# Expert 3's gate matrix outside the ring, three pieces of vector work moved, and attention outputs computed transposed

## What was changed

1. **Attention outputs.** The softmax weights are scaled on VectorE (`job_scale`, and in step 5 for the compressed part) before they are transposed. Each output is then computed with the values as the stationary matrix, 64 columns for each of the two groups, and the transposed probabilities of two heads as the moving one, so it comes out transposed; VectorE only adds it into `o_nsaT`. The transposes of `o_nsa` and their copies by ScalarE are gone, and the rows of the branch weight are reordered on the host.
2. **Spectrum.** The short convolution of the last projection stands behind the product of spectra.
3. **Overflow table.** `places_beyond` stands behind the vector work of expert 0; that of expert 1 is unrolled.
4. **Expert 3's gate matrix** goes to five places outside the ring that are free by then, loaded during the mixer. The ring slot that it had takes expert 5's gate matrix one turn earlier.

```diff
@@ -164,7 +163,8 @@
         merge = sb("merge", NB, 2, D)
-        ctl = sb("ctl", NB, 32)
+        misc = sb("misc", 1024)
+        ctl = misc[:, 0:64].rearrange("p (b n) -> p b n", b=NB)
         small = sb("small", 512)
@@ -220,19 +219,17 @@
         kcT = unit[7][:, 192:224].rearrange("p (g n) -> p g n", g=NSA_G)
-        v_cmp = unit[7][:, 256:768].rearrange("p (h d) -> p h d", d=NSA_D)
+        v_cmp = unit[7][:, 256:768].rearrange("p (r g d) -> p r g d", g=NSA_G, d=NSA_D)
         p_cmp = unit[7][:, 768:1024].rearrange("p (b h n) -> p b h n", b=NB, n=CMP_STRIDE)
...
         probsT = hT_flat[:, 0:1024].rearrange("p (h n) -> p h n", n=P)
-        o_nsa = hT_flat[:, 1024:2048].rearrange("p (b n) -> p b n", b=NB)
-        obT = own[:, 3, :].rearrange("p (h t) -> p h t", t=T)
+        o_nsaT = hT_flat[:, 1024:2048].rearrange("p (r t) -> p r t", t=T)
...
         OUTPUTS_TURNED = 2 * (N_LEVEL + N_CHUNK) + 4
-        job_heads = lambda flat, half: flat.rearrange("p (g r d) -> p g r d", g=NSA_G, r=NSA_R)[:, :, 2 * half:2 * half + 2, :]
@@ -369,6 +366,10 @@
                   silu_z[:, 0, :], silu_z[:, 1, :]])
+        squares_flat = squares.rearrange("p n t -> p (n t)")
+        GATE_HOMES = [misc, rows[:, R_FIN1:R_FIN1 + D], squares_flat[:, CUM * P:(CUM + 8) * P], squares_flat[:, (CUM + 8) * P:N_SQ * P], own[:, 2, BANK:]]
+        EXTRA_GATE = [home[:, n * DE:(n + 1) * DE] for home in GATE_HOMES for n in range(home.shape[1] // DE)]
+        EXTRA_ITEM = 3
         SPARE_DOWN = [hT_flat[:, k * BANK:(k + 1) * BANK] for k in range(4)] + [own[:, 0, BANK:], own[:, 1, BANK:], own[:, 3, 0:BANK], own[:, 5, BANK:]]
@@ -616,9 +617,17 @@
             load_spare(1, 4, 6, gatedT_flat)
+            gate = dram["w_exp"][EXTRA_ITEM].rearrange("p i n -> p (i n)")
+            sp.wait_ge(sig("o_nsa_ready"), 1)
+            sp.wait_ge(sig("x3_step"), 4)
+            sp.wait_ge(sig("four2_made"), since("four2_made", 1))
+            for n in range(3):
+                sp.dma_start(GATE_HOMES[n], gate[:, 2 * n * DE:2 * (n + 1) * DE]).then_inc(sig("extra_loaded"), 16)
             sp.wait_ge(sig("hy_normed"), since("hy_normed", 4))
...
             load_spare(1, 2, 4, m_unit[3])
+            for n in range(3, 5):
+                sp.dma_start(GATE_HOMES[n], gate[:, (n + 3) * DE:(n + 4) * DE]).then_inc(sig("extra_loaded"), 16)
             sp.wait_ge(sig("out2_made"), since("out2_made", 2))
@@ -631,11 +640,17 @@
             load_part(0, 4, 0, ITEM_SLOTS[0][0])
-            load_item(1, 3)
+            sp.wait_ge(sig("item_gu_made"), 2)
+            load_item(1, EXTRA_ITEM, (1,))
+            load_part(1, EXTRA_ITEM + 2, 0, ITEM_SLOTS[1][0])
+            load_item(1, EXTRA_ITEM, (2,))
             load_item(0, 4, (1,))
-            with sp.Fori(0, (N_EXP - 6) // 2) as i:
+            sp.wait_ge(sig("item_gu_made"), 4)
+            load_item(1, EXTRA_ITEM + 2, (1, 2))
+            load_item(0, 6)
+            with sp.Fori(0, (N_EXP - 8) // 2) as i:
                 for k in range(2):
-                    load_item(1 - k, 2 * i + 5 + k)
+                    load_item(1 - k, 2 * i + 7 + k)
@@ -881,7 +896,8 @@
                     for b in range(NB):
-                        m = pe.matmul(ps[:, 4 + b, :], p_cmpT[:, b, :], v_cmp.rearrange("p h d -> p (h d)"), start=True, stop=True)
+                        for r in range(NSA_R):
+                            m = pe.matmul(ps[:, 4 + b, r * P:(r + 1) * P], v_cmp[:, r].rearrange("p g d -> p (g d)"), p_cmpT[:, b, :], start=True, stop=True)
                     m.then_inc(sig("o_cmp_made"), 1)
@@ -914,7 +930,7 @@
                 b = JOBS[q][0]
-                pe.wait_ge(sig("probs_ready"), q + 1)
+                pe.wait_ge(sig("probs_scaled"), q + 1)
                 if q:
@@ -925,10 +941,11 @@
                 pe.wait_ge(sig("probsT_ready"), q + 1)
-                for h in range(4):
-                    for kb in range(b + 1):
-                        m = pe.matmul(ps[:, 7, h * NSA_D:(h + 1) * NSA_D], probsT[:, h * (b + 1) + kb, :],
-                                      nsa[:, kb, 14 + 4 * kind + h // 2, :], start=(kb == 0), stop=(kb == b))
+                by_head = probsT[:, 0:4 * (b + 1), :].rearrange("p (h k) t -> p h k t", h=4)
+                for kb in range(b + 1):
+                    for g in range(NSA_G):
+                        m = pe.matmul(ps[g * NSA_D:(g + 1) * NSA_D, 7, 0:2 * P], nsa[:, kb, 14 + 4 * kind + g, :],
+                                      by_head[:, 2 * g:2 * g + 2, kb, :], start=(kb == 0), stop=(kb == b))
                 m.then_inc(sig("o_job_made"), 1)
@@ -1017,14 +1034,11 @@
             project_branch(0, oaT, 1, 0)
+            project_branch(0, oaT, 1, 1)
             pe.wait_ge(sig("o_nsa_ready"), 1)
             for b in range(NB):
-                transposes(4 + b, [o_nsa[:, b, n * P:(n + 1) * P] for n in range(4)], "ob_turned")
-            project_branch(0, oaT, 1, 1)
-            pe.wait_ge(sig("ob_ready"), NB)
-            for b in range(NB):
                 for half in range(2):
-                    project_branch(1, obT, b, half)
+                    project_branch(1, o_nsaT, b, half)
@@ -1351,7 +1365,8 @@
                 down_turn = half - 1 if par == 0 else half + 1
-                item(par, n, gate_up_tiles(ITEM_SLOTS[par]), [(f"item{par}_{k}_loaded", 16 * turn) for k in range(2)],
+                gate_turn = turn if par == 0 or isinstance(half, int) else half
+                item(par, n, gate_up_tiles(ITEM_SLOTS[par]), [(f"item{par}_0_loaded", 16 * gate_turn), (f"item{par}_1_loaded", 16 * turn)],
                      ITEM_SLOTS[par][2], (f"item{par}_2_loaded", 16 * down_turn))
@@ -1382,7 +1397,8 @@
             item(0, SPARE_ITEM, SPARE, [("spare_loaded", 96)], None, ("spare_down_loaded", 80))
-            ring_item(1, 3, 1)
+            item(1, EXTRA_ITEM, [EXTRA_GATE, gate_up_tiles(ITEM_SLOTS[1])[1]], [("extra_loaded", 16 * len(GATE_HOMES)), ("item1_1_loaded", 32)],
+                 ITEM_SLOTS[1][2], ("item1_2_loaded", 32))
             with pe.Fori(0, N_EXP // 2 - 3) as i:
@@ -1545,11 +1561,6 @@
                 attention_step(t)
-            for b in range(NB):
-                act.wait_ge(sig("ob_turned"), b + 1)
-                act.activation(obT[:, :, b * P:(b + 1) * P], ps[:, 4 + b, :].rearrange("p (h t) -> p h t", t=P), ACT.Copy)\
-                   .then_inc(sig("ob_ready"), 1)
-
             def merged_out(b):
@@ -1948,8 +1959,10 @@
                         dve.tensor_copy(kcT[gp, g, :], ps[gp, 4, 64:80])
-                    dve.tensor_tensor(v_cmp, spread(ps[:, 4, 128:192], 1, NSA_H), spread(cols[:, C_BLK:C_BLK + NSA_H], 2, NSA_D), ALU.mult)\
-                       .then_inc(sig("kv_cmp_ready"), 1)
+                    for g in range(NSA_G):
+                        ins = dve.tensor_tensor(v_cmp[:, :, g, :], spread(ps[:, 4, 128:192], 1, NSA_R),
+                                                spread(cols[:, C_BLK + g * NSA_R:C_BLK + (g + 1) * NSA_R], 2, NSA_D), ALU.mult)
+                    ins.then_inc(sig("kv_cmp_ready"), 1)
                 elif t == 4:
@@ -1963,20 +1976,24 @@
-                    dve.tensor_tensor(p_cmp, p_cmp, spread(vis[:, 0], 2, NSA_H), ALU.mult).then_inc(sig("p_cmp_ready"), 1)
+                    dve.tensor_tensor(p_cmp, p_cmp, spread(vis[:, 0], 2, NSA_H), ALU.mult)
                     link(dve.reciprocal(total, total))
...
                     link(ins)
+                    dve.tensor_tensor(p_cmp, p_cmp, spread(total, 3, CMP_STRIDE), ALU.mult).then_inc(sig("p_cmp_ready"), 1)
                 elif t == 7:
                     dve.wait_ge(sig("o_cmp_made"), 1)
-                    dve.tensor_tensor(o_nsa.rearrange("p b (h d) -> p b h d", d=NSA_D),
-                                      ps[:, 4:6, :].rearrange("p b (h d) -> p b h d", d=NSA_D), spread(total, 3, NSA_D), ALU.mult)\
+                    dve.tensor_copy(o_nsaT.rearrange("p r (b t) -> p b r t", b=NB), ps[:, 4:6, :].rearrange("p b (r t) -> p b r t", r=NSA_R))\
                        .then_inc(sig("o_cmp_out"), 1)
...
                     job_maxima(t - 8)
+                    if t == 9:
+                        job_scale(0)
                 elif t > FIRST_TURN and (t - FIRST_TURN) % 2:
                     q = (t - FIRST_TURN) // 2
+                    if q + 1 < N_JOB:
+                        job_scale(q + 1)
                     job_out(q)
@@ -1997,25 +2014,29 @@
-            def job_out(q):
+            def job_scale(q):
                 b, kind, half = JOBS[q]
+                nk = (b + 1) * P
                 sums = soft[:, 32 + 4 * q:36 + 4 * q]
...
                 gate = gates(b, 1 + kind).rearrange("p (g r) -> p g r", g=NSA_G)[:, :, 2 * half:2 * half + 2]
+                p = probs[q % 2][:, 0:4 * nk].rearrange("p (h n) -> p h n", n=nk)
                 dve.wait_ge(sig("probs_ready"), q + 1)
...
                 link(dve.tensor_tensor(by_group, by_group, gate, ALU.mult))
```

(44 more changed lines are left out.)

## The program it belongs to

```python
# layer 1, attention branch: 8 heads of 64 in 2 groups, three softmaxes, gated and summed
return gb[..., 0:1] * o_cmp + gb[..., 1:2] * o_sel + gb[..., 2:3] * o_win
...
merged = sigmoid(merge_a) * (o_a @ w_branch_gdn) + sigmoid(merge_b) * (o_b @ w_branch_nsa)
```

## Where the time went without the edit

| what | value |
|---|---|
| time, median of 3 (lowest, highest) | 1110.99 us (1109.92, 1111.61) |
| the profiled execution's own time, its span | 1107.76 us, 1105.8 us |
| mean granted clock of TensorE | 0.936 of full |
| busy: TensorE, VectorE, ScalarE | 958.3, 489.1, 235.3 us |
| chain that ended last: TensorE, DMA, VectorE | 58%, 30%, 6% |
| expert weights in the chain (DMA into the ring) | 30% of the span |
| stretch 184 to 254 us (attention and GDN): TensorE busy | 66.75 of 70 us |
| transposes of `o_nsa` in the chain | 0.87 us |
| expert weights: one load into the ring | 2048 KB |

### Profiler output for the unedited kernel

The page is one execution under the profiler, slowest core; times in us unless marked ns, Lnnn a source line. Parts: engine busy times, 40 slices in busy tenths (PEclk is TensorE's granted clock), DMA queues, the critical chain, the costliest instruction groups (busy, mean ns, idle before and its releaser), DMA issues.

```text
span 1105.8 us, 19262 instructions
## 1 busy us (share of the span) xinstructions
PE 958.3 (87%) x8112; PEld 647.0 (59%) x8112; DVE 489.1 (44%) x1232; ACT 235.3 (21%) x475; POOL 4.7 (0%) x11
## 2 busy tenths in 40 slices
PE   7999999999999999999998988867766677776666
PEld 6986558764489999544685555434433344443433
DVE  4892926653385565557238464312222222221222
ACT  2016113351121111002111032312122221122122
POOL 0100000000000000000000000000000000000000
PEclk9999999989999999999999989978888888888888
DMA  9744432013344444745006468999999999999996
GB/s 367 277 153 153 152 122 110 1 57 132 134 152 153 153 167 191 291 152 197 32 1 276 161 257 374 426 430 428 428 428 428 428 429 429 427 428 428 429 429 264
DMA packets 25965, 289.58 MB, mean 262 GB/s; under 512 B 2968, under 2 KB 4601, under 8 KB 7993
## 3 DMA queue, kind: packets, MB, share of 16 engines
q1 hardware_dynamic: 25912, 288.83, 64.1%
HBM read 287.77 MB, written 1.05 MB: 261 GB/s over the span
## 4 chain that ended last, share of the span: by engine, by line
PE 58%; DMA 30%; DVE 6%; issue 3%; ACT 1%; SPq 1%; ACTq 0%; DVEq 0%
DMA sb_ring<-w_exp 30%; PE ps L1107 11%; PE ps L406 7%; PE ps L743 6%; PE ps L1145 6%; PE ps L705 4%; PE ps L1199 3%; PE ps L1039 3%; PE ps L1008 2%; PE ps L1093 1%; PE ps L732 1%; PE ps L1209 1%; PE ps L1183 1%; PE ps L930 1%; DMA sb_ring<-w_in 1%
## 5 line engine op out<-in xcount | busy, mean ns | idle before, releaser
L406 PE MATMUL ps<-sb_ring,sb_own 128*32 128x256 f32 x1984 | 160.9, 495 | 112.7 <-DMA sb_ring<-w_exp 112.1
L406 PEld LDWEIGHTS ps<-sb_ring,sb_own 128*32 128x32 f32 x1984 | 89.9, 141 | 183.1 <-issue 166.9
L2469 DVE TENSOR_TENSOR sb_own<-sb_own,ps 128x128 f32<-128x128 f32 x32 | 9.2, 288 | 321.0 <-ACT sb_own L1656 321.0
L1107 PE MATMUL ps<-sb_nsa,sb_ring 128*128 128x128 f32 x640 | 74.7, 275 | 0.0
L1107 PEld LDWEIGHTS ps<-sb_nsa,sb_ring 128*128 128x128 f32 x640 | 73.1, 192 | 0.0
L426 PE MATMUL ps<-sb_ring,sb_own 128*32 128x256 f32 (+1 forms) x1024 | 61.8, 383 | 6.3 <-DVE sb_own L2469 5.3
L705 PE MATMUL ps<-sb_ring,sb_hT 128*128 128x512 f32 (+1 forms) x160 | 63.6, 555 | 0.0
L1667 ACT ACTIVATE sb_own<-ps 128x256 f32<-128x256 f32 x32 | 12.3, 385 | 219.8 <-PE ps L406 219.8
L1107 PE MATMUL ps<-sb_hT,sb_ring 128*128 128x128 f32 x480 | 56.9, 275 | 0.0
L1107 PEld LDWEIGHTS ps<-sb_hT,sb_ring 128*128 128x128 f32 x480 | 55.3, 192 | 0.1
L426 PEld LDWEIGHTS ps<-sb_ring,sb_own 128*32 128x32 f32 x1024 | 30.9, 111 | 33.2 <-issue 12.4
(11 more groups left out here) (532 smaller groups left out, 1453.8 us busy)
## 6 DMA issues: line engine op xcount, KB each, us to landing
sb_ring<-w_exp SPq DMA_DIRECT2D x91, 2048.0 KB, 22.1
sb_ring<-w_in SPq DMA_DIRECT2D x13, 2048.0 KB, 7.9
sb_ring<-w_gu SPq DMA_DIRECT2D x11, 2048.0 KB, 7.9
sb_ring<-w_dn SPq DMA_DIRECT2D x10, 1024.0 KB, 6.6
sb_ring<-w_out SPq DMA_DIRECT2D x4, 2048.0 KB, 8.0
sb_ring<-w_branch SPq DMA_DIRECT2D x2, 2048.0 KB, 8.0
sb_ring<-w_in SPq DMA_DIRECT2D x2, 1024.0 KB, 8.2
sb_ring<-cmp_w SPq DMA_DIRECT2D x1, 2048.0 KB, 8.0
```

What stands on the lines that cost most here:

```text
L406: m = pe.matmul(ps[group(j), 2, 0:256], hgT[:, k, :], w[j // 2][k][:, (j % 2) * 256:(j % 2 + 1) * 256], start=(k == 0), stop=(k == KT - 1))
L1107: m = pe.matmul(out[:, i, :], w[:, k, i * P:(i + 1) * P], h[:, k, :], start=start and i == 0 and k == 0, stop=(k == KT // 2 - 1), skip_gro ...
```

## A guess before measuring

TensorE was taken to bound the kernel up to the experts, DMA from there on. Gains of 3 (attention) + 2.8 (spectrum) + 2.9 (overflow table) + 4.9 (gate matrix) = 13.6 us gave 1097.4 us, range 1093.5 to 1102.5.

## Measured

New time over old: 0.9957, so close to no change.

The kernel takes 1106.35 us (8 runs, 1104.59 to 1107.72) against 1110.74 us before (8 runs, 1109.66 to 1113.86): a ratio of 0.9957, with a 95% interval of 0.9944 to 0.9970. It is 4.4 us faster, where 13.6 were forecast. The profiled execution took 1104.59 us, with a span of 1102.8 us.

The account below looks back on a forecast made before the run.

Parts of the forecast that it names:

- spectrum: Before the inverse transform: moving the 4.8 us convolution brings back only TensorE's 2.77 us wait for VectorE, 2.8 us gained.
- gate matrix: Experts' loads, DMA full at 426 GB/s: 2 MB fewer, transferred earlier while DMA idles during the mixer, 4.9 us gained.
- overflow table: Between first experts: VectorE takes up expert 0's silu 3.6 us earlier, loads restart earlier, 2.9 us of DMA idling come back.
- attention: Attention stretch: shorter output jobs and no final transposes, against VectorE scaling of some 1.14 us per large job; 3 us net gain.
- strongest way to a slower kernel: Attention: eight jobs lengthen 2 us each, experts' first weights held up; 18 us lost against 10 gained, 1119 us; slower 0.02.

## Afterwards

### Why the prediction was wrong

The forecast was 1097.4 us, between 1093.5 and 1102.5, 13.6 us under the time before; measured were 1106.35 us, 4.4 under it. Two of its four terms, spectrum and gate matrix, held to 0.2 us; the overflow table's came out larger. The one for attention had the wrong sign.

**Main cause.** The change multiplies the softmax weights by their normalization on VectorE between the exponential and the transposes, eight times, 0.69 or 1.23 us each and 7.7 us in sum. This costs more than the transposed products save. With the attention part alone put back to the old form the kernel took 1096.92 us, 9.4 us less than the changed one. With the changed attention kept but the eight multiplications left out it took 1096.65 us, 9.7 us less. Both differences are of medians; the traces put the loss itself at 7.6 us.

**Attention, forecast as 3 us gained, was 7.6 us lost** in two pairs of traces (stage of 248.3 us to 255.9 us). The step compared a saving of 6.9 us on TensorE with a cost that it put at about 4 us in all, because it charged the scaling only where the last jobs are not covered by other TensorE work. That is the step that failed. The forecast had named this way itself, as its strongest way to a slower kernel (every one of the eight jobs lengthened by the scaling and its waits, by 2 us each), but gave a slower kernel a chance of 0.02; the runs bear out the mechanism, with 9.8 us where that case took 16.

- *The saving was too large.* The matmuls themselves came out nearly as priced: 8 records in 1.08 us for a large job instead of 16 in 2.00, and 4 in 0.65 us for a small one instead of 8 in 1.10. But with the scaling and its waits off the path the stage shortened by 3.4 us and not 6.9: the transposes still waited 3.1 us for VectorE's additions, where they had waited 0.2 us before. TensorE's share of 66.75 in 70 us said that TensorE was full, and not that the next engine had slack.
- *The cost was too small.* The length of one scaling was about right (1.14 us taken, 1.23 us measured); where it counts was wrong. VectorE's chain through one large job (exponential, reciprocal and gate, scaling, addition, maxima) came round in 7.0 to 7.8 us, and TensorE's waits for it in front of the transposes rose from 0.2 to 10.8 us. Leaving out 7.7 us of scaling shortened the stage by 9.8 us, of which a part goes with the clock (below). VectorE's sequence is fixed: it waits for the next job's exponential before it adds the last output. The Trainium skill, on the page "DVE: scalar operands, raw-bit mode, write accounting and state across instructions", section "Flops that outlive an instruction", says that the engine's queue is a single one, worked in order; the trace agrees, the addition starting at 234.24 us, behind the scaling that began at 233.10. This order is the small part: with the scaling already left out, taking it away as well shortened the stage by another 1.2 us. What it costs while the scaling is there was not measured.
- *The clock was not in the sum.* Over the 70 us from 184 to 254 us the granted clock averaged 0.95 before the change and 0.90 after it, with 0.63 in the last 14 us, where part of the time was at the lower level of 1.2 GHz; an output product there took 1.97 us and not 1.08. The same attention code, in the kernel that had expert 3's gate matrix back in the ring, met an average of 0.95 with the same waits and took 253.3 us. So about 2.6 us of the 7.6 go with the clock, and 5.0 are lost without it. The Trainium skill, page "TensorE: Matmul & The Clock Gate", section "What's actually happening", says that the default is the throttled state and that activity releases it. The trace agrees in so far as the slow products follow TensorE's longest wait, 2.79 us, in both of these kernels. But how much TensorE waits does not set the clock by itself: with the multiplications left out it waited 9.6 us in the stretch at a clock of 1.00, before the change 3.0 us at 0.95. Why the clock fell where it did stays open.

**The spectrum, forecast as 2.8 us gained, gave 3.0.** The short convolution cost VectorE 4.8 us ahead of the product of spectra, but TensorE had waited only 2.77 us for it. The wait is gone, the inverse transform behind it is 0.3 us shorter, and the stage is 348.7 us against 351.7. No run moved this convolution alone, but the stage is the same to 0.01 us with the old attention and with the gate matrix put back. Pricing the move by the wait, and not by the work moved, was right.

**The overflow table, forecast as 2.9 us gained, gave 4.7,** which is the last stage of the kernel with the gate matrix put back (468.00 us) against that before (472.73). The forecast took DMA's idle share between the first experts, 21% of 14 us, as the gain; of it 4% stayed. The stage holds more than the table, though, and no run moved the table alone: TensorE's wait before expert 0's down product fell from 4.66 to 1.05 us, and that product itself from 3.56 to 1.93 us. The routing ahead of it also ran 1.3 us shorter (29.2 against 30.5 us from the start of the last mixer product to the gather of expert 0). It contains no changed instruction; two of its products took 3.51 and 5.40 us instead of 3.94 and 6.29, at a granted clock of 0.87 instead of 0.77. If these 1.3 us come back in full, some 3.4 us are left for the table, among them the faster down product, which the forecast of 2.9 had not counted; its closeness is in part luck.

**The gate matrix, forecast as 4.9 us gained, gave 4.8.** Put back alone it raised the time from 1106.35 to 1111.18 us. In the traces the last stage rose by 5.2 us, from 462.81 to 468.00. The experts are bound by transfers at 428 GB/s, so a transfer that moves to where DMA idles is worth its full length.

**Start.** The first long group of matmuls begins 2.3 us later in the trace after. That need not come from the change: the kernel with the attention part put back showed both starts, 24.67 and 26.84 us, in two traces.

### What to carry to other kernels

Moving work from behind an accumulation to in front of it changes not only its amount (here 256 elements a row became 512 or 1024) but its place: price it at full length if the next engine waits for its result, however idle the engine that does it looks (here VectorE, busy 40.2 of 70 us). A share of 95% on one engine does not say that the others have slack; before counting a saving on it, add up the circle of dependencies through the others for one turn (here 7.0 to 7.8 us) and compare. Where one resource is really full, as DMA was at 428 GB/s, and in a single wait, as the 2.77 us before the inverse transform, the simple price holds to a few tenths of a microsecond.

### What the runs showed of the hardware

- A stage's length depends on TensorE's clock even when neither its code nor its data change: 255.9 us in the changed kernel (twice), 253.3 us in the one that differs only in the experts' loads. The clock in 184 to 204 us was 0.91 in one and 1.00 in the other. Up to 198.5 us the two agree to 0.1 us; at 205 us they are 1.5 us apart, with the same waits.
- Less waiting did not always mean a higher clock: 0.95 with 3.0 us of TensorE's waits in 70 us (before), 0.95 with 14.6 us (gate matrix put back), 0.90 with 14.5 us (changed kernel), 1.00 with 9.6 us (multiplications left out).
- The start varies by over 2 us between executions of one program. In the late ones TensorE's first group of 32 records took 8.6 to 9.5 us, in the two earlier ones 7.1, with a granted clock of 1.00 in all of them. Why is open.
- Two column groups of 64 worked side by side: 8 records of 256 columns took 1.01 to 1.08 us, 0.13 us each, against 0.22 us for a record of 256 columns at full width.
